# Token columns split 256 and 288, turns moved off the sample unit, and a 34-place tail, in a decoder step on one core

## The diff under test

The convolution's units and the shared expert's products take the 544 tokens as 256 and 288 columns, in two banks, one after the other for each k. The turn of the unit ahead of a sample unit comes one unit later, together with the sample's own. The tail's rows are read back in the order prompt tiles, then sample, into 34 places, none of which is used twice; four sample rows stand one below the other in one place and are summed by a product with a stacked identity. VectorE begins a tile's adds when half of its eight transfers have landed, and TensorE takes both halves of the columns of a pair side by side.

```diff
 ORDER = [4, 0, 1, 2, 3]
+TAIL = [0, 1, 2, 3, 4]
...
 CONV = 2
+HALF = SEQ // 2
...
-        back = [at(m_ring + D * i, D) for i in range(8)] + [at(m_smp + D * i, D) for i in range(6)] + [
-            at(m_mod + D * i, D) for i in range(4)] + [at(m_qk + D * i, D) for i in range(4)] + [
-            at(m_hT + 2 * D + D * i, D) for i in range(2)]
+        back = [at(m, D) for m in [m_ring + D * i for i in range(8)] + [m_hT + 2 * D + D * i for i in range(6)] + [
+            m_qk + 5440, m_vr + D] + [m_kn + D * i for i in range(18)]]
+        stack = at(m_vr + 2 * D, NS)
...
+        def row_of(j, e):
...
+            if TAIL[j] != SAMPLE:
+                return back[TOP * j + e]
+            return back[TOP * j + e // 4][NS * (e % 4):NS * (e % 4 + 1), :]
...
         s_lrow, s_fin, s_yout = sem("s_lrow"), sem("s_fin"), sem("s_yout")
-        s_yf = s_ring[RING:RING + TILES]
+        s_yf = s_ring[0:2 * TILES]
...
-        def shared_samples(f, q):
-            return pb[6][:, 64 * q:64 * q + NS] if f else pb[2 + q][:, 0:NS]
+        def shared_halves(f, q):
...
+            a_, b_ = ((0, 1), (0, 1), (4, 5), (3, 2))[2 * f + q]
+            return pb[a_][:, 0:HALF], pb[b_][:, 0:NTOK - HALF]
...
                 eng.wait_ge(s_yo[b], 16 * filled(b, YB_N)[1] * groups + 16)
-            for j, tt in enumerate(ORDER):
+            for j, tt in enumerate(TAIL):
...
                 for e in range(TOP):
-                    m = TOP * j + e
-                    if m >= len(back) and e == 0:
-                        eng.wait_ge(s_sum, 2 * (j - len(back) // TOP) + 2)
-                    eng.dma_start(back[m % len(back)][0:nt(tt), :], own_rows[tok(tt), e, :]).then_inc(s_yf[j], 16)
+                    eng.dma_start(row_of(j, e), own_rows[tok(tt), e, :]).then_inc(s_yf[2 * j + e // 4], 16)
...
                         dst = (uT, gT)[(z - 30) // 2][:, z % 2, :]
-                        eng.activation(dst[:, 0:SEQ], pb[z % 2][:, :], ACT.Copy)
-                        eng.activation(dst[:, SEQ:NTOK], pb[2 + z % 2][:, 0:NS], ACT.Copy).then_inc(s_pjv, 1)
+                        eng.activation(dst[:, 0:HALF], pb[z % 2][:, 0:HALF], ACT.Copy)
+                        eng.activation(dst[:, HALF:NTOK], pb[2 + z % 2][:, 0:NTOK - HALF], ACT.Copy).then_inc(s_pjv, 1)
...
                 eng.wait_ge(s_su, 2 * f + 1)
-                eng.activation(sg[:, f, 0:SEQ], pb[4 * f][:, :], ACT.Silu)
-                eng.activation(sg[:, f, SEQ:NTOK], shared_samples(f, 0), ACT.Silu).then_inc(s_sg, 1)
+                early, later = shared_halves(f, 0)
+                eng.activation(sg[:, f, 0:HALF], early, ACT.Silu)
+                eng.activation(sg[:, f, HALF:NTOK], later, ACT.Silu).then_inc(s_sg, 1)
...
                 y_evac(NT - 1)
-            for j, tt in enumerate(ORDER):
+            for j, tt in enumerate(TAIL):
...
                         for k in range(KD):
-                            eng.matmul(pb[z % 2][:, :], lhsT=w[:, k, P * j:P * (j + 1)], rhs=hT[:, k, 0:SEQ],
+                            eng.matmul(pb[z % 2][:, 0:HALF], lhsT=w[:, k, P * j:P * (j + 1)], rhs=hT[:, k, 0:HALF],
...
                                        start=(k == 0), stop=(k == KD - 1))
-                        for k in range(KD):
-                            mm = eng.matmul(pb[2 + z % 2][:, 0:NS], lhsT=w[:, k, P * j:P * (j + 1)],
-                                            rhs=hT[:, k, SEQ:NTOK], start=(k == 0), stop=(k == KD - 1))
+                            mm = eng.matmul(pb[2 + z % 2][:, 0:NTOK - HALF], lhsT=w[:, k, P * j:P * (j + 1)],
+                                            rhs=hT[:, k, HALF:NTOK], start=(k == 0), stop=(k == KD - 1))
...
                         mm.then_inc(s_pj, 1)
-                    if 1 <= z <= 20:
-                        qk_turn(z - 1)
+                    if z <= 21:
+                        for turned in {0: (), 1: range(max(0, z - 2), min(z, 20))}.get(z % TILES, (z - 1,)):
+                            qk_turn(turned)
...
-            def shared_prompt(f, q, ks):
+            def shared_product(f, q, ks):
...
                 w = ring[slots_of[(n_g, n_u)[q]]][:, 0:KD * FE].rearrange("p (k n) -> p k n", k=KD)
+                early, later = shared_halves(f, q)
...
                 for k in ks:
-                    eng.matmul(pb[4 * f + q][:, :], lhsT=w[:, k, P * f:P * (f + 1)], rhs=h2T[:, k, 0:SEQ],
+                    eng.matmul(early, lhsT=w[:, k, P * f:P * (f + 1)], rhs=h2T[:, k, 0:HALF],
...
-            def shared_rest(f, q):
-                w = ring[slots_of[(n_g, n_u)[q]]][:, 0:KD * FE].rearrange("p (k n) -> p k n", k=KD)
-                for k in range(KD):
-                    mm = eng.matmul(shared_samples(f, q), lhsT=w[:, k, P * f:P * (f + 1)],
-                                    rhs=h2T[:, k, SEQ:NTOK], start=(k == 0), stop=(k == KD - 1))
-                mm.then_inc(s_su, 1)
+                    mm = eng.matmul(later, lhsT=w[:, k, P * f:P * (f + 1)], rhs=h2T[:, k, HALF:NTOK],
+                                    start=(k == 0), stop=(k == KD - 1))
+                if ks[-1] == KD - 1:
+                    mm.then_inc(s_su, 1)
...
-            shared_prompt(0, 0, range(KD))
-            shared_rest(0, 0)
+            shared_product(0, 0, range(KD))
...
             ranks()
-            shared_prompt(0, 1, range(0, 3))
+            eng.wait_ge(s_sg, 1)
+            shared_product(0, 1, range(0, 3))
...
             served(0, NE)
-            eng.wait_ge(s_sg, 1)
...
             units()
-            shared_prompt(0, 1, range(3, 7))
+            shared_product(0, 1, range(3, 7))
...
             places()
-            shared_prompt(0, 1, range(7, KD))
-            shared_rest(0, 1)
-            shared_prompt(1, 0, range(0, 3))
+            shared_product(0, 1, range(7, KD))
+            shared_product(1, 0, range(0, 3))
...
             slots(0, 0)
-            shared_prompt(1, 0, range(3, KD))
-            shared_rest(1, 0)
-            shared_prompt(1, 1, range(KD))
+            shared_product(1, 0, range(3, KD))
+            shared_product(1, 1, range(KD))
...
             eng.wait_ge(s_sg, 2)
-            shared_rest(1, 1)
...
             def shared_down(u):
-                tt, half = ORDER[u // 2], u % 2
+                tt, half = TAIL[u // 2], u % 2
...
-            def expert_sum(u):
-                tt, half = ORDER[u // 2], u % 2
-                n, m = nt(tt), TOP * (u // 2)
-                for e in range(0, TOP, 2):
-                    eng.wait_ge(s_pair, (m + e) // 2 + 1)
-                    mm = eng.matmul(pb[u % 8][0:n, :], lhsT=ident[0:n, 0:n],
-                                    rhs=back[(m + e) % len(back)][0:n, 512 * half:512 * half + 512], start=False,
-                                    stop=(e == TOP - 2))
-                mm.then_inc(s_sum, 1)
+            def expert_sum(j):
+                n, banks = nt(TAIL[j]), [pb[(2 * j + half) % 8] for half in range(2)]
+                if TAIL[j] == SAMPLE:
+                    eng.wait_ge(s_pair, 4 * (TILES - 1) + 1)
+                    for half in range(2):
+                        eng.matmul(banks[half][0:n, :], lhsT=stack, rhs=back[TOP * j][:, 512 * half:512 * half + 512],
+                                   start=False, stop=True).then_inc(s_sum, 1)
+                else:
+                    for e in range(0, TOP, 2):
+                        eng.wait_ge(s_pair, (TOP * j + e) // 2 + 1)
+                        for half in range(2):
+                            mm = eng.matmul(banks[half][0:n, :], lhsT=ident[0:n, 0:n],
+                                            rhs=row_of(j, e)[:, 512 * half:512 * half + 512], start=False,
+                                            stop=(e == TOP - 2))
+                            if e == TOP - 2:
+                                mm.then_inc(s_sum, 1)
...
                 shared_down(u)
-            for u in range(2 * TILES):
-                if u >= 8:
-                    shared_down(u)
-                expert_sum(u)
+            for j in range(TILES):
+                if j == 2:
+                    shared_down(8)
+                    shared_down(9)
+                expert_sum(j)
...
                         nat = upP[:, m, 2:2 + SEQ].rearrange("p (l r) -> p r l", r=DIL)
-                        eng.tensor_tensor(nat, pb[z % 2][:, :].rearrange("p (r l) -> p r l", r=DIL),
-                                          uT[:, m, 0:SEQ].rearrange("p (r l) -> p r l", r=DIL), ALU.mult)
-                        eng.tensor_tensor(upS[:, m, :, 2:2 + T], pb[2 + z % 2][:, 0:NS].rearrange("p (b t) -> p b t", t=T),
+                        ur = uT[:, m, 0:SEQ].rearrange("p (r l) -> p r l", r=DIL)
+                        for r0, bank in ((0, pb[z % 2]), (DIL // 2, pb[2 + z % 2])):
+                            eng.tensor_tensor(nat[:, r0:r0 + DIL // 2],
+                                              bank[:, 0:HALF].rearrange("p (r l) -> p r l", r=DIL // 2),
```

(24 more changed lines are left out.)

## The computation

```python
h = _rmsnorm(x, norm1_g) * (1 + sc1) + sh1
proj = h @ w_in                      # q, k, v (768 each), then u, gate_b, gate_c (256 each)
q, k, v, u_in, gate_b, gate_c = jnp.split(proj, ...)
q = _rmsnorm(q.reshape(B_, T_, N_ATTN_HEADS, HEAD_DIM), q_norm_g)
k = _rmsnorm(k.reshape(B_, T_, N_ATTN_HEADS, HEAD_DIM), k_norm_g)
...                                  # dilated window attention, three groups
u = gate_c * u_in
up = jnp.concatenate([conv_prev.astype(u.dtype), u], axis=1)
conv_out = gate_b * sum(conv_w[j] * up[:, j:j + T_] for j in range(CONV_K))
x = x + g1 * (jnp.concatenate([attn, conv_out], axis=-1) @ w_o)
h2 = _rmsnorm(x, norm2_g) * (1 + sc2) + sh2
...                                  # router: sigmoid scores, top 8 of 64 experts by groups
routed = ...                         # per token the sum over its 8 experts of gate * down(silu(gate) * up)
shared = (jax.nn.silu(xt @ w_gate_s) * (xt @ w_up_s)) @ w_down_s
x = x + g2 * (routed + shared)
```

## The kernel as it stood

| | |
|---|---|
| time, median of 3 | 1171.94 us (1170.7 to 1174.16) |
| profiled execution, its time | 1172.41 us |
| span of the profiled execution | 1170.3 us |
| TensorE busy, mean granted clock | 1078.9 us (92% of the span), 0.965 |
| VectorE, ScalarE, GpSimd busy | 434.1, 197.9, 183.6 us |
| transfers, mean rate | 372.10 MB, 318 GB/s |
| rate in the last four slices of 29.3 us | 379, 158, 409, 214 GB/s |
| rate in the slice from 497 to 527 us | 372 GB/s |
| chain of waits, share of the span | PE 75%, DMA 15%, DVE 5% |
| tile read back in the tail (own_d) | 32 transfers of 512 KB, 12.4 us each to landing |

### Its profile

One profiled execution on the slowest core, in us unless ns is written; L12 is line 12 of the kernel. 1 busy time (PEld: TensorE's weight loads), 2 busy tenths in 40 slices (PEclk: granted clock), 3 DMA queues, 4 the chain that ended last, 5 costly groups with the idle time before them and its releaser, 6 DMA issues.

```text
span 1170.3 us, 15543 instructions
## 1 busy us (share of the span) xinstructions
PE 1078.9 (92%) x5582; PEld 523.3 (45%) x5582; DVE 434.1 (37%) x933; ACT 197.9 (17%) x427; POOL 183.6 (16%) x240
## 2 busy tenths in 40 slices
PE   5999899998999996999998889989899798999997
PEld 3355455555777565543343333433334333333332
DVE  0444786404554347731222212222123211223165
ACT  4311111002333014001111111111111111111100
POOL 1012123102120101231111111121111210212100
PEclk9999999996999997999999989999999999999989
DMA  9889799864563932399999999999999999999495
GB/s 314 292 301 319 253 344 318 243 205 179 178 175 108 335 140 95 151 372 384 423 407 417 396 381 410 407 410 401 393 410 405 409 362 421 387 414 379 158 409 214
DMA packets 81055, 372.10 MB, mean 318 GB/s; under 512 B 12513, under 2 KB 27438, under 8 KB 52807
## 3 DMA queue, kind: packets, MB, share of 16 engines
q1 hardware_dynamic: 50160, 269.80, 58.6%
q0 software_dynamic: 23312, 69.67, 17.4%
q10 hardware_dynamic: 7540, 32.07, 7.7%
HBM read 354.24 MB, written 58.01 MB: 352 GB/s over the span
## 4 chain that ended last, share of the span: by engine, by line
PE 75%; DMA 15%; DVE 5%; SPq 2%; issue 2%; ACT 1%; DVEq 0%; POOLq 0%; ACTq 0%
PE pb L1534 23%; PE pb L1552 11%; DMA mem<-in_w_up_e 11%; PE pb L1237 10%; PE pb L1125 5%; PE pb L1392 4%; PE pb L1241 4%; DMA mem<-own_d 2%; PE pb L1152 2%; PE pb L1370 2%; PE pb L1464 2%; PE pb L1311 2%; PE pb L1588 1%; PE pb L1324 1%; DMA mem<-in_w_ada 1%
## 5 line engine op out<-in xcount | busy, mean ns | idle before, releaser
L1534 PE MATMUL pb<-mem 128*32 128x512 f32 (+2 forms) x1600 | 330.7, 618 | 39.4 <-DMA mem<-in_w_up_e 36.5
L1534 PEld LDWEIGHTS pb<-mem 128*32 128x32 f32 (+2 forms) x1600 | 105.4, 134 | 217.0 <-issue 213.2
L1552 PE MATMUL pb<-mem 128*32 128x512 f32 (+2 forms) x800 | 159.9, 596 | 2.7 <-ACT mem L1099 2.7
L2044 DVE SCALAR_TENSOR_TENSOR mem<-pb,mem 128x256 f32<-128x256 f32 x44 | 29.9, 678 | 278.4 <-ACT mem L1095 278.4
L1237 PE MATMUL pb<-mem 128*128 128x384 f32 x384 | 129.1, 490 | 0.0
L1125 PE MATMUL pb<-mem 128*128 128x128 f32 (+3 forms) x593 | 91.6, 287 | 30.4 <-DMA mem<-in_k_cst 11.0
L1125 PEld LDWEIGHTS pb<-mem 128*128 128x128 f32 (+3 forms) x593 | 67.0, 147 | 111.9 <-issue 80.0
L842 POOL DMA_INDIRECT own_d<-mem x44 | 46.4, 1053 | 384.0 <-DVE mem L2051 268.9
L1237 PEld LDWEIGHTS pb<-mem 128*128 128x128 f32 x384 | 71.3, 190 | 57.0 <-issue 9.4
L1552 PEld LDWEIGHTS pb<-mem 128*32 128x32 f32 (+2 forms) x800 | 50.5, 130 | 80.6 <-issue 80.6
L2051 DVE COPY mem<-pb 128x512 f32<-128x512 f32 x44 | 30.4, 691 | 130.2 <-PE pb L1552 130.2
(11 more groups left out here) (264 smaller groups left out, 1008.1 us busy)
## 6 DMA issues: line engine op xcount, KB each, us to landing
mem<-in_w_gate_e SPq DMA_DIRECT2D x64, 1024.0 KB, 11.2
mem<-in_w_up_e SPq DMA_DIRECT2D x64, 1024.0 KB, 15.0
mem<-in_w_down_e SPq DMA_DIRECT2D x64, 1024.0 KB, 13.1
mem<-in_w_ada SPq DMA_DIRECT2D x24, 1024.0 KB, 8.8
mem<-own_d SPq DMA_DIRECT2D x32, 512.0 KB, 12.4
mem<-in_w_in SPq DMA_DIRECT2D x8, 1536.0 KB, 11.7
mem<-new_d POOLq DMA_DIRECT2D x16, 512.0 KB, 7.6
out<-in_cache_k_w ACTq DMA_DIRECT2D x8, 1020.0 KB, 7.3
```

The source lines that it names most:

```text
L1534: mm = eng.matmul(pb[t % 2][lo:hi, :].rearrange("p (q f) -> p q f", q=2), lhsT=xT[:, k, lo:hi], rhs=wgu[SERVED.index(c) % WB_N][:, :, k, : ...
L1552: mm = eng.matmul(pb[2 + half][lo:hi, :], lhsT=he[:, f, lo:hi], rhs=wdn[SERVED.index(c) % WB_N][:, f, 512 * half:512 * half + 512], start= ...
L2044: eng.scalar_tensor_tensor(out=hh.rearrange("p (k f) -> p f k", k=2), in0=pairs(pb[t % 2][:, FE:2 * FE]), scalar=gd[t][:, 0:1], in1=pairs( ...
```

## Forecast, written ahead of the run

Each stage had its own limit: TensorE in the convolution, VectorE's normalisation at the turns, transfers in the tail. Savings of 7, 2, 3 and 8 us, together 20, took 1171.9 to 1152 us, range 1144 to 1160.

## Timing with the edit

Faster: a run takes 1.4% less time than it did.

The changed kernel takes 1157.5 us (median of 4 runs, 1156.51 to 1158.43), against 1171.59 us before; the ratio is 0.9862 with a 95% interval of 0.9844 to 0.988. It is faster by 14 us, where 20 were forecast; 1157.5 lies within the range of 1144 to 1160.

A forecast was written before the change was run, and what follows sets the result against it.

The forecast's parts named there:

- Convolution, forecast 7 us: Convolution's projection on TensorE: 256 and 288 columns take 7.6 us a product against 8.6 to 8.8, 7 us over six products.
- The strongest way to the other side: Convolution and shared expert: weight loads bind narrow passes at 0.33 us or more, ten products lose 2 us each; about 1180 us, chance 0.02.
- Shared expert, forecast 2 us: Four shared-expert products save as much each as the convolution's, but the first hides behind VectorE's routing; 2 us counted.
- The reserve that the transfers behind would swallow part of it: Behind the shared expert: the expert weights that follow already fill the transfers, so only 2 us were counted.
- Turns (the transposes of q and k rows), forecast 3 us: Turns right behind a sample unit wait for VectorE's normalisation; moving them one unit on saves 3 of 4.4 us.
- moved one unit on, they find it done: Turns behind a sample unit: one unit later VectorE's normalisation is finished, so waits of 1.9 and 2.5 us go.
- as the forecast had feared: The sample's own turn: it waits 1.9 us for VectorE too, and that wait may grow.
- Tail, forecast 8 us: Tail's read-back and sums: 34 places, sample last and packed, last tile's adds begun at its half; 8 us saved.
- the first prompt tile lands some 6 us sooner: Tail: with the sample last and packed into two places, the first prompt tile's landing comes some 6 us earlier.
- the waits for a free place: Tail: with 34 places no transfer waits for a sum, which takes out about 1 us.

## Looking back

### Why the sum was too large and its sign right

The main cause of the outcome is the convolution's split: its six products take 48.9 us instead of 56.4, on the path, and with them alone put back the kernel takes 1166.95 us, 0.9944 of before instead of 0.9862. The new tail adds some 4 us and the shared expert's split 2 to 3, by the lengths of their stages; the moved turns add nothing. That is 7.5 + 4 + 2.5 = 14 us, what was measured. Timed with one part at a time put back, the kernel was 9.6 us slower without the convolution's split, 4.8 without the shared expert's, 2.8 without the new tail and 0.5 faster without the moved turns; each of these is uncertain by some 3 to 4 us, and only the first two are clear of noise.

**Convolution, forecast 7 us: right.** The forecast took 0.22 us a pass for 256 columns from a row of the same width, and 7.6 us a product. A product takes 7.3 us. The strongest way to the other side, that narrow passes would be bound by a weight load at 0.33 us or more, did not come: 256 columns take 0.215 us a pass and 288 take 0.24. (By the forecast's own terms, 20 us lost there, 4 gained in the tail and 3 at the turns, that way leads to 1185 us and not to 1180.) What the split took away are the 32-column passes, 1.71 us for 16, 0.107 each. The Trainium skill, "TensorE: Matmul & The Clock Gate", section "LDWEIGHTS (loading the stationary operand)", gives a weight load the number of its columns over 1.2 GHz, which makes an estimate of 107 ns for 128 columns; by that a 32-column pass costs its weight load and not its columns, and the trace's 0.107 us agrees.

**Shared expert, forecast 2 us: about right.** The stage to the first expert product went from 36.9 to 34.8 us. With these products alone put back it took 37.7 us and the kernel 1161.8 us, 0.41% slower than the whole change. The reserve that the transfers behind would swallow part of it was not borne out: with these products put back the expert products took 577.6 us, where two kernels with the split took 575.6 and 576.1, so the loop did not give the time back.

**Turns (the transposes of q and k rows), forecast 3 us, measured none: wrong.** The forecast counted 3 of the 4.4 us that turns behind a sample unit wait for VectorE's normalisation, because "moved one unit on, they find it done". The turns do find it done; the step that failed is to count their wait as gone. The unit that now follows the sample unit at once needs its bank emptied by the same chain on VectorE, one instruction of 0.6 us earlier, so a wait of 1.26 us in front of a turn became one of 0.67 in front of the unit. The sample's own turn then waits 2.45 us instead of 1.90, as the forecast had feared, and the clock that was granted behind that wait fell (0.69 over 4 us), so that the next unit took 6.87 us instead of 5.43. All six profiled kernels with the turns moved show this drop, and the two with the turns in their old place don't. Waits behind this chain fell from 6.3 to 4.4 us and the slower products took most of it back. The stage of these units takes 167.0 us with the old order and 166.9 or 167.1 with the new one where the clock is low at its start (0.79 over 8 us), and 165.7 against 165.6 where it isn't. With the turns alone put back the kernel takes 1156.7 us, the same.

**Tail, forecast 8 us, measured 4: right in mechanism, the size was off.** The term that was mis-sized is "the first prompt tile lands some 6 us sooner": it does, 13.1 us after the first issue instead of 18.7. But the end hangs on the last tile, and that lands only 2.7 us sooner (48.2 instead of 50.9 us). The forecast moved the whole row of tiles by what it had found at the first, as if the sample's 1 MB, moved to the end, ran behind the last tile. It runs beside it: with the sample's rows held back until the last tile had landed, that tile landed 1.2 us sooner, and with the stores of the finished tiles held back, 1.4 us sooner. Between its opening and its close the stream runs at about 410 GB/s before and after, and the bytes that are read back did not change; what the new order gained is the slow opening (183 and 270 GB/s in the first 8 us before, 237 and 413 after: 0.8 MB, 1.9 us). The other 0.8 us are not traced to a cause. They are not the waits for a free place, which the forecast put at about 1 us: SyncE waited 9.5 us for places before, but the transfers already issued went on at 407 to 418 GB/s all that time. The Trainium skill, "DMA: Bandwidth & Descriptors", section "Queues, rings and completion order", says that one copy is split over up to 16 engines which finish on their own, so that completion does not follow the order of issue; the 1.2 us agree with that, since transfers issued later held up a tile issued before them; the runs show no engine by itself. Behind the last landing the time fell from 15.6 to 14.4 us, which with the 2.7 makes the 4 us.

So the sum of 20 us was too large by two terms, the turns by 3 us and the tail by 4, both on the hopeful side, and the measured 14 us stayed within the range.

### What to carry to other kernels

A remainder of 32 columns cost 0.107 us for each pass of its own here, and as part of a wider pass 0.025 (0.24 us for 288 columns, 0.215 for 256); so split the columns evenly, once a row of the profile shows that the narrower width keeps its rate per column. When a wait is moved by reordering, look for what the next instruction needs from the same chain: a bank that had to be emptied held it to within one instruction's length (0.6 us) of the old wait here. In a stream that is bound by its bytes, an earlier first landing says little of the last one (5.6 us at the first tile were 2.7 at the last); count the bytes, small transfers and stores among them, up to the last landing, and take that for a rough figure: 1.05 MB less brought the last landing 1.2 to 1.4 us forward, where bytes over rate give 2.6.

### What the runs showed that was not expected

Behind the convolution TensorE waited 2.4 us both before and after, and ran at half its clock (1.2 GHz of 2.4) for some 20 us before, 10 after, and 14 with the convolution's products alone put back to 512 and 32 columns. The attention took 111.9, 108.7 and 109.1 us in those profiles, so 3 us of this pair of traces go with a clock's stretch, and no part that was put back alone brought them back. The expert loop scatters by 3 us (574.7 to 577.7) between profiles of kernels that have the same loop. In the one pair of before and after the two nearly cancel, 3.2 us less and 2.4 us more. Parts of a change that are worth 2 us can't be read from one pair of profiles; only the stage's own length, repeated in several kernels, and the timed kernel with that part put back did so here.
